# Attention passes: the modulation product moved behind the transposes of the weights, and the copy of its rows behind the exponents

### What does this kernel compute?

```python
def modulation(cond, w_mod, b_mod):
    m = jax.nn.silu(cond) @ w_mod + b_mod          # w_mod is 1024 x 6144 in each layer
    return jnp.split(m[..., None, :], N_MOD, axis=-1)

# diff_attention, one block of 128 queries, 4 heads, 256 + 512 keys for the latent tokens
s1 = jnp.einsum('bqhd,bkhd->bhqk', qa.astype(f32) * scale, k1f)
s2 = jnp.einsum('bqhd,bkhd->bhqk', qc.astype(f32) * scale, k2f)
p = jax.nn.softmax(s1, axis=-1) - lam * jax.nn.softmax(s2, axis=-1)
return jnp.einsum('bhqk,bkhe->bqhe', p, vf)
```

### Which lines change?

On TensorE `turn_p(a - 2)` comes ahead of `site_product()`, directly behind the scores. On ScalarE `site_rows()` comes behind both exponents, behind the tanh of the first two passes and behind `evac_p(a - 2)`, which copies the transposed weights; it stood between the two exponents. The order of `site_turn()` on TensorE is as it was: behind `pv` and ahead of the next pass's scores.

```diff
@@ TensorE, for a in range(NA + 3)
                     scores(a)
                 if a < 2:
                     project_in(8 * NT - 2 + a)
+                if 2 <= a < NA + 2:
+                    turn_p(a - 2)
                 if a != SKIP:
                     site_product()
-                if 2 <= a < NA + 2:
-                    turn_p(a - 2)
                 if a >= 3:
                     pv(a - 3)
                 if a != SKIP:
@@ ScalarE, for a in range(NA + 5)
                     evac_o(t)
                 if a < NA:
                     exps(a, 0)
-                if a != SKIP:
-                    site_rows()
-                if a < NA:
                     exps(a, 1)
                 if a < 2:
                     tanh_z(8 * NT - 2 + a)
                 if 2 <= a < NA + 2:
                     evac_p(a - 2)
+                if a != SKIP:
+                    site_rows()
                 if a == SKIP - 1:
                     split_hi(W_OUT[0])
```

### What did one profiled run look like?

How to read it: one execution, slowest core, us unless ns; L and a number is a source line. 1 busy time by engine, 2 the same in 40 slices (tenths; PEclk the granted TensorE clock), 3 DMA queues, 4 the chain that set the end, 5 groups by cost and what they waited for, 6 DMA issues and landing times.

```text
span 1486.4 us, 23015 instructions
## 1 busy us (share of the span) xinstructions
PE 1422.9 (96%) x8916; PEld 1260.0 (85%) x8916; DVE 1053.4 (71%) x1699; ACT 546.5 (37%) x981; POOL 75.5 (5%) x140
## 2 busy tenths in 40 slices
PE   4999999899899999999999999989999999999996
PEld 3899998666688998998999879868899899889985
DVE  3694566677667976776776796756797677677678
ACT  3333352266426422332332244443642233223322
POOL 1300000010200000000000010001000000000001
PEclk8999999999999999999999999999999999999998
DMA  9701233586722412312221522551231231222151
GB/s 315 221 29 58 86 119 123 164 274 210 269 86 71 143 58 86 114 59 84 85 85 58 212 76 66 180 198 58 71 142 59 84 114 63 79 85 88 58 180 71
DMA packets 131084, 173.80 MB, mean 117 GB/s; under 512 B 3682, under 2 KB 103386, under 8 KB 130994
## 3 DMA queue, kind: packets, MB, share of 16 engines
q1 hardware_dynamic: 123250, 146.57, 30.5%
q0 software_dynamic: 6928, 23.34, 4.7%
q10 hardware_dynamic: 816, 2.65, 0.5%
HBM read 163.63 MB, written 8.91 MB: 116 GB/s over the span
## 4 chain that ended last, share of the span: by engine, by line
PE 82%; DVE 8%; ACT 5%; issue 2%; DMA 2%; POOL 0%; SPq 0%; DVEq 0%; ACTq 0%
PE ps L728 39%; PE ps L1233 20%; PE ps L710 7%; PE ps L719 4%; PE ps L763 3%; DVE convT L1892 2%; PE ps L1072 1%; PE ps L1095 1%; ACT h_full L1603 1%; DVE wlo L1806 1%; ACT whi L1345 1%; ACT tmp L1603 1%; PE ps L1083 1%; DMA vec_rows<-in_b_mod_l 1%; DMA raw<-in_w_mod_l 1%
## 5 line engine op out<-in xcount | busy, mean ns | idle before, releaser
L1345 ACT ACTIVATE whi<-raw 128x512 fp32r<-128x512 f32 (+2 forms) x186 | 175.4, 953 | 370.6 <-PE ps L728 308.6
L728 PE MATMUL ps<-whi,hid_hi 128*128 128x512 f32 x640 | 249.6, 390 | 0.0
L728 PE MATMUL ps<-wlo,hid_hi 128*128 128x512 f32 x640 | 249.2, 389 | 0.0
L728 PE MATMUL ps<-whi,hid_lo 128*128 128x512 f32 x640 | 249.0, 389 | 0.0
L1806 DVE TENSOR_TENSOR wlo<-raw,whi 128x512 fp32r<-128x512 f32 (+2 forms) x186 | 201.7, 1093 | 25.4 <-ACT whi L1345 21.9
L2246 DVE TENSOR_TENSOR acc<-acc,ps 128x512 f32<-128x512 f32 x120 | 80.2, 683 | 121.8 <-PE ps L728 121.8
L728 PE MATMUL ps<-whi,h_hi 128*128 128x256 f32 (+1 forms) x480 | 157.5, 328 | 4.6 <-DVE h_lo L2608 2.6
L728 PE MATMUL ps<-wlo,h_hi 128*128 128x256 f32 (+1 forms) x480 | 153.5, 320 | 0.0
L728 PE MATMUL ps<-whi,h_lo 128*128 128x256 f32 (+1 forms) x480 | 153.4, 320 | 0.0
L728 PEld LDWEIGHTS ps<-whi,hid_lo 128*128 128x128 f32 x640 | 120.2, 188 | 25.1
L728 PEld LDWEIGHTS ps<-whi,hid_hi 128*128 128x128 f32 x640 | 120.1, 188 | 25.0 <-DVE wlo L1806 0.8
(11 more groups left out here) (337 smaller groups left out, 2736.0 us busy)
## 6 DMA issues: line engine op xcount, KB each, us to landing
raw<-in_w_mod_l SPq DMA_DIRECT2D x39, 1024.0 KB, 5.3
raw<-in_w_up_l SPq DMA_DIRECT2D x32, 1024.0 KB, 5.5
raw<-in_w_down_l SPq DMA_DIRECT2D x32, 1024.0 KB, 4.9
raw<-in_w_in_l SPq DMA_DIRECT2D x12, 1024.0 KB, 5.2
raw_att<-in_w_mod_l SPq DMA_DIRECT2D x5, 1024.0 KB, 7.6
raw<-in_w_out_l SPq DMA_DIRECT2D x5, 1024.0 KB, 5.0
x_spill<-x_tok POOLq DMA_DIRECT2D x10, 512.0 KB, 2.9
x_tok<-x_spill POOLq DMA_DIRECT2D x10, 512.0 KB, 6.0
```

Of the source, the lines that this page charges most:

```text
L728: mm = pe.matmul(out, a_of(still, k), w_of(part, k), start=(first and k == 0 and part == 0 and still == 0), stop=(last and k == nk - 1 and ...
L1345: act.activation(ring_piece(whi, w, g), piece(w, g), ACT.Copy).then_inc(hi_done, 1)
```

### How long did it take before?

| | us |
|---|---|
| time, median of 3 runs (lowest to highest) | 1488.91 (1488.26 to 1489.28) |
| the profiled execution: its span (no separate time was taken of it) | 1486.4 |
| TensorE matmul busy | 1422.9 (96%) |
| TensorE weight load busy | 1260.0 (85%) |
| VectorE busy | 1053.4 (71%) |
| ScalarE busy | 546.5 (37%) |
| GpSimd busy | 75.5 (5%) |

### Faster or slower?

The kernel now needs 0.89% more time.

| | before | after |
|---|---|---|
| time, median (lowest to highest), us | 1488.59 (1487.84 to 1489.28), 4 runs | 1501.83 (1500.15 to 1506.05), 4 runs |
| ratio after to before, 95% interval | | 1.0089 (1.0073 to 1.0105) |
| the profiled execution: its own time, us | none taken | 1500.53 |
| its span, us | 1486.4 | 1498.7 |
| TensorE matmul busy, us | 1422.9 | 1428.6 |

The change makes the kernel 13.2 us slower, 0.89%. Both profiles have 23015 instructions; TensorE waits more. The timeline of the kernel after shows one full pass, number 10 of the loop, as the earlier trace rows did before. Columns: start us, duration us, engine, line, operation, and in brackets the idle time before it and what ended it.

What follows compares the result with a forecast made beforehand. It took the ring of scores and nearly full TensorE as close limits, with the turn waiting for late rows after the change. Thirteen passes about +14, first two about 0.5 saved each, end near zero: about +12.5, 1501.4 us, range 1496.5 to 1506.

Steps and rivals of the forecast that it cites:

- The length of a full pass: In the loop, second exponent, weight copy, rows, turn and scores follow in line: about 5.95 us instead of 4.86, 1.1 more.
- The number of passes: Fourteen loop passes (2 to 15) have full rows and weights to transpose; thirteen of them lose, together about +14 us.
- The pass that waited for a DMA: One of the fourteen full passes waits for a DMA anyway and hides its 1.1 us loss.
- The first two passes: No weights to copy there; the second exponent no longer waits for the rows, saving about 0.5 us each.
- The passes at the end: The small passes at the end of the loop change by near zero.
- What TensorE could gain: TensorE idles 0.17 us before the scores, so it can use 0.17 of the 0.26 us taken out of the ring.
- the ring of scores, maxima and exponents: Scores, two maxima and two exponents set the start of the next scores; the change takes 0.26 us out.
- The other side: Weight copy and rows overlap TensorE's work, only the ring counts, fourteen passes save 0.17 us each: 1486.5 us; faster 0.03.
- The reason given against it: Against the 1486.5 us case: in a full pass pv, the product with the values, ends before the rows can.
- Moving the product earlier or later than the transposes does not matter to that.: On TensorE, the order of modulation product and weight transposes does not matter to its idle time before the turn.

### Why was the prediction right?

The main cause of the measured 13.2 us is that TensorE's turn of the modulation rows, which stands ahead of the next scores, waits for a row copy that ScalarE reaches only behind the second exponent and the copy of the transposed attention weights. With only ScalarE's order changed the kernel took 1.0087 times the time before, with the whole change 1.0089. The wait is in the trace of the changed kernel, 0.83 us of idle load time before the turn in a pass of 5.91 us. With the rows put ahead of the weight copy but still behind the exponents, they started 0.68 us earlier and the pass of the loop was 0.70 us shorter, at a ratio of 1.0031. With the order of before kept in passes 2 to 15 and the new one in all others the slowdown was gone, at 0.9991 (0.9980 to 1.0003).

Point by point:

- **The length of a full pass.** The prediction made it 5.95 us instead of 4.86, and the trace has 5.91. The path was right: second exponent, weight copy, rows, turn, scores. From the end of the scores the second exponent started at +1.96 (+1.98 predicted), the weight copy at +2.85 (+2.86), the rows at +3.54 (+3.6); the turn followed 0.44 later (0.43) and the scores 0.36 behind it (0.42). But the prediction's own terms do not give its figures: a weight copy at +2.86 that lasts 0.82 ends at +3.68, not at +3.6, and with +3.68 the pass would be 6.09 us, 1.23 more than before, and the kernel with thirteen such passes and the saving of the first two about 1503.9. The rows started 0.69 us after the start of the weight copy, though the trace gives that copy 0.80, so two copies on ScalarE overlap here by 0.11. The prediction names no such overlap; that its rounding stood in for it was luck.
- **The number of passes.** Thirteen passes were to give about +14 us; passes 2 and 4 to 15 gave 1.10 + 10.42 + 1.90 = 13.4 us.
- **The pass that waited for a DMA** was to hide its loss. It took 5.92 us instead of 6.19, so it gave 0.27 us back besides.
- **The first two passes** were to save about 0.5 us each; they saved 1.04 us together, and they took the same 13.01 us in the kernel that had the order of before in passes 2 to 15 only.
- **The passes at the end** were called near zero; they were 1.40 us shorter. Of that 1.05 us is one pass, 5.07 us at a granted clock of 0.66 before and 4.02 us at 1.00 after, so it cannot be laid to the change from one trace of each.
- **What TensorE could gain.** The prediction held that the ring of scores, maxima and exponents set the start of the scores, and that TensorE could use 0.17 us of what the ring lost, the time it stood idle before them. The traces do not bear this out. In the changed kernel the second exponent was over at 337.53 and the next scores were loaded at 339.01, 1.48 us later, and the same 0.17 us of idle load time stands between the turn and the scores. Before the change the load of the turn ended at 337.77, and 0.17 us later the scores were loaded. So TensorE's own instructions, one behind the other with that pause, already fill the 4.86 us. This step did not enter the forecast, only the way to a faster kernel.
- **The other side.** That way to a faster kernel, 1486.5 us, was that only the ring counts. The ring did lose its 0.24 us (the second exponent started at +1.96 instead of +2.20), but it did not bound the pass, and by the 0.17 us above there was little or nothing to gain; no run shortened the ring with the turn in time, so this is not tested by itself. The reason given against it held: the product with the values ended at 338.00, and the rows were copied from 338.21 on. ScalarE takes its instructions in the order of its program, and the turn depends on the last of them: the modulation product's matmuls started at 335.40 and lasted 1.07 us, and its rows were copied at 338.21, directly behind the weight copy. The Trainium skill says of the ScalarE, VectorE and GpSimd queues that they are "strict FIFO" ("PSUM — Partial Sum Buffer", section "Engine vs sequencer instructions"). The trace agrees.
- **"Moving the product earlier or later than the transposes does not matter to that."** This holds for the whole change: with the product ahead of the transposes and only ScalarE's order changed the pass was 5.91 us too, and the turn waited 1.03 us instead of 0.83. It does not hold where the rows come in time. With only TensorE's order changed passes 4 to 13 took 5.05 us instead of 4.86, since the new order has two pauses of the weight load there, 0.17 and 0.41 us, where the old had one of 0.41. I had expected 4.86 us from that kernel. Its time was 1.0022 times that before (1.0011 to 1.0032), of which these passes explain about half. The Trainium skill has a rule for such places, "Mode switching requires drain" ("TensorEngine Tiling (Array Packing)", section "Key Properties"): the product uses the array as 128*32, its neighbours as 128*128. The pauses lie where that form changes, and none lies between the two 128*128 groups. By that rule the new order has one change of form more in a pass; that the drain is what costs the 0.19 us no run here tried by itself.

The sum was 1501.4 us and the time 1501.83 us. That is closer than the terms are. The terms written down (+14 for the full passes, -1 for the first two) add up to +13, and the prediction went on with +12.5. Measured in the profiles the loop gave +10.7: 0.6 less in the full passes, 0.3 less in the DMA pass, 1.4 less at the end. Another +1.6 us lies in the second layer, at a lower granted clock, and the medians of the timed runs differ by 0.9 us more than the two profiles do. These partly cancel, so the closeness to half a microsecond is luck; the term of the full passes carries the result.

### What carries over to other kernels?

When an instruction is moved later in an engine's program, look up who waits for its output and in which place of *that* engine's program the waiter stands: the cost here is not that the copy is late, but that an instruction which needs it stands ahead of the next pass's first one. Count both rings from one common point of time with the start times of a trace, and take the step from one instruction to the next on an engine from start to start: the weight copy lasted 0.80 us, but the rows started 0.69 us behind its start. And on a nearly full TensorE try groups of the same form next to each other: order alone was worth 0.19 us in a pass of 4.86. A short idle time that the profile lays to another engine need not be that engine's: the 0.17 us before the scores stayed when the exponents were over 1.48 us earlier.

### What did the runs show of the hardware?

- Placing sixteen 128*32 matmuls between two groups of 128*128 matmuls, instead of ahead of both, made the sequence 0.19 us longer (3.14 us instead of 2.95) with no wait on another engine. The load paused 0.17 us going into the 128*32 group and 0.41 us coming out of it, and not at all between the two 128*128 groups.
- The load also paused 0.17 us between the turn of the rows (128*128) and the scores (64*128), in the full passes of every kernel measured, whether the exponents ended 0.20 us before the scores were loaded or 1.48 us before.
- Two copies that follow each other on ScalarE overlap in the trace: one of 128x768 that lasted 0.80 us started at 337.52, and the next started at 338.21, 0.69 us later.
- The granted clock of one short stretch differed between executions. In pass 18 it was 0.66 before the change, behind 2.28 us in which TensorE stood idle, 1.00 after it (1.76 us idle), and 0.51 with only TensorE's order changed (2.74 us idle); these are means over a stretch between the two levels of 1.2 and 2.4 GHz. The pass took 5.07, 4.02 and 6.73 us. The windows of the three profiles, in that order; columns: window in us, its length, busy us of TensorE, its loads, VectorE, ScalarE and GpSimd, granted clock, DMA share, GB/s.

```profile
373.49:378.56 5.07, 5.07 (x37) 4.15 (x37) 2.66 (x11) 2.50 (x8) 0.00 (x0) 0.66 1.07 355
```

```profile
384.69:388.71 4.02, 3.72 (x37) 2.73 (x37) 2.44 (x11) 2.36 (x8) 0.00 (x0) 1.00 1.06 351
```

```profile
375.53:382.26 6.73, 6.73 (x38) 4.78 (x38) 2.66 (x11) 2.60 (x8) 0.00 (x0) 0.51 1.07 351
```

Between these three profiles the pass differed by up to 2.7 us, 0.2% of the whole time. A difference of that size between two profiles should be looked up in the granted clock before it is explained.
